# One decoder layer on eight cores: W_o run one slot later, its squares over two banks, values one block per slot

## What was changed

PE's list: `e_tr(p)` and both halves of `wo` move behind the next slot's `pt`; `e_tr(p - 1)` stands ahead of `pv(p)`, `wo(p - 1, 0)` behind `qk(p + 1, 1)`. The projections of a slot are placed anew (three in the first slot of four, two in the others), and `values` makes one block in each slot, four blocks ahead, in bank 5. `pv` moves to bank 0. ACT squares both banks of W_o in one instruction. DVE gives out z two slots late, and `mixT` moves behind the evacuation of the first turns. POOL's list and the late slots follow.

```diff
-CHUNKS = ('k', 'q0', 'q1', 'u3', 'u2', 'u1', 'u0', 'q2', 'q3')
-PARTS = ((('k',), ('q0',), ('q1',), ()), (('u3',), ('u2',), ('u1',), ()), (('u0',), ('v1',), ('q2',), ()), (('q3',), ('v2', 'v3'), ('v4',), ()))
+CHUNKS = ('k', 'q0', 'q1', 'u3', 'u2', 'q2', 'u1', 'q3', 'u0')
+PARTS = (('k', 'q0', 'q1'), ('u3', 'u2', None), ('q2', 'u1', None), ('q3', 'u0', None))
-PARTB = (7, 5, 7, 7)
+PARTB = (7, 5, 7)
+VALB = 5
...
 def pv_bank(p):
-    return PTB if p < LATE else TRB if p == NSLOT - 1 else late_bank(p, 3)
+    return late_bank(p, 3) if LATE <= p < NSLOT - 1 else TRB
...
 mix_pe, p < LATE:
             pt(p, 0)
             pt(p, 1)
             part(0)
             if p > 0:
-                wo(p - 1, 0)
+                e_tr(p - 1)
             pv(p)
+            part(1)
             sample(p)
             qk(p + 1, 1)
+            if p > 0:
+                wo(p - 1, 0)
             sample(p, 4)
             pool_mm(p)
             sample(p, 8)
             if p > 0:
                 wo(p - 1, 1)
             sample(p, 12)
-            part(1)
+            if values_of_slot(p) is not None:
+                values(values_of_slot(p), VALB)
             if norm_of_slot(p) is not None:
                 a_tr(norm_of_slot(p))
             part(2)
             qk(p + 2, 0)
-            e_tr(p)
-            part(3)
...
 mix_act:
-    def g_sq(p, half):
-        act.activation(out=t.sq_out[:], in_=bank(t, st.ring[("wo", p, half)]), func=AF.Square,
-                       accum_out=t.ssq[4 + p % 2][:, half:half + 1]).then_inc(s.g_sq, 1)
+    def g_sq(p):
+        act.wait_ge(s.wo_mm, 2 * p + 2)
+        b = wo_bank(p, 0)
+        act.activation(out=t.sq_out[:].rearrange("p (a b) -> p a b", a=2), in_=t.ps[:, b:b + 2, :], func=AF.Square,
+                       accum_out=t.ssq[4 + p % 2][:, 0:1]).then_inc(s.g_sq, 1)
...
             pt_evac(p)
-            exps(p + 1, 0, (0,))
+            exps(p + 1, 0, (0, 1))
             part(0)
-            exps(p + 1, 0, (1,))
+            f_sq_attn(p)
             if norm_after_slot(p) is not None:
                 a_sq(norm_after_slot(p))
-            if p > 0:
-                g_sq(p - 1, 0)
-            f_sq_attn(p)
+            part(1)
             if p != 10:
                 sample(p)
+            exps(p + 1, 1, (0, 1))
             f_sq_pool(p)
-            exps(p + 1, 1, (0,))
-            exps(p + 1, 1, (1,))
-            mix_in_pool(p)
             if p > 0:
-                g_sq(p - 1, 1)
+                g_sq(p - 1)
             if p == 10:
                 sample(p)
-            part(1)
             sink_exp(p + 1)
-            part(3)
+            mix_in_pool(p)
             part(2)
...
 mix_dve, p < LATE, as it stands after the change (the branches for p of 0, 1, 6 and 11 are left out):
             score(p + 1, 0, 0)
             pt_evac(p)
             score(p + 1, 0, 1)
             recip(p)
             if bi == 0:
                 diff(super_of(B), 3)
             mixT(p - 1)
             attn(p)
             z_out(p - 2)
             score(p + 1, 1, 0)
             score(p + 1, 1, 1)
             a_scale(norm_of_slot(p))
             sample(p)
             a_mean(norm_after_slot(p))
             if sn is not None and bi == 2:
                 diff(sn, 0)
             if sn is not None and bi == 3:
                 diff(sn, 1)
                 diff(sn, 2)
             f_mean(p)
             v_evac(values_of_slot(p))
             g_mean(p - 1)
             a_evac(norm_of_slot(p))
             mix_in_attn(p)
```

More of the change, by code:

```diff
@@ L326, in build_program @@
             t.mixT = sb(s1, "mixT", [128, 8, 128], BF16)
-            t.sq_out = sb(s1, "sq_out", [128, 512], BF16)
+            t.sq_out = sb(s1, "sq_out", [128, D], BF16)
             t.k0m = sb(s1, "k0m", [128, 16], BF16)
@@ L485, in pt_bank @@
         return (TRB, PTB)[half]
-    return (PTB, TRB)[half] if p < LATE else late_bank(p, 2 * half)
+    return (PTB, TRB)[half] if p < LATE else late_bank(p, half)
 LATE = 29
@@ L509, in up_bank @@
         n = 2 * k + hv
-        return late_bank(LATE + n // 4, (1, 4, 5, 6)[n % 4])
+        return late_bank(LATE + n // 4, (2, 4, 5, 6)[n % 4])
     if k < NEARLY:
@@ L585, in mul_unit @@
                        op=ALU.mult).then_inc(s.a_mul, 1)
-def v_column(B):
-    return 128 if B > 4 and (B - 1) % 4 == 2 else 0
 def next_super(p):
@@ L632, in parts_of, with values_of_slot @@
     sn, bi = next_super(p)
-    return (sn, ((), (), (), ())) if sn is None else (sn, PARTS[bi])
+    return (sn, (None, None, None)) if sn is None else (sn, PARTS[bi])
+def values_of_slot(p):
+    B = ORD[p]
+    return B + 4 if 0 < B <= 28 else None
 def mix_pe(pe, t, s, st):
@@ L658, in project, with values @@
         ins.then_inc(s.g_mm, 1)
-    def values(B, bk=None):
+    def values(B, bk):
         sn, bi = super_of(B), (B - 1) % 4
         pe.wait_ge(s.a_xT, B + 1)
[L663 to L668, removed]
+        wait_bank(take_bank(st, ("v", B), bk, *((s.kv_rows, 2) if B == 32 else (s.v_sb, B)))[1])
         c0, c1 = (512, 768) if B == 32 else (640, 768)
-        v0 = v_column(B)
         for c in range(8):
-            ins = pe.matmul(out=bank(t, bk)[:, v0:v0 + c1 - c0], lhsT=t.xT[sn % 2][:, c, bi * 128:(bi + 1) * 128], rhs=t.W_in[:, c, c0:c1],
+            ins = pe.matmul(out=bank(t, bk)[:, 0:c1 - c0], lhsT=t.xT[sn % 2][:, c, bi * 128:(bi + 1) * 128], rhs=t.W_in[:, c, c0:c1],
                             start=(c == 0), stop=(c == 7))
@@ L881, in mix_pe @@
         sn, parts = parts_of(p)
+        units = early_units(p)
         def part(i):
[L884 to L890, removed]
+            if parts[i] is not None:
+                project(sn, parts[i], PARTB[i])
         def up_of(i):
-            if units:
-                up_unit(pe, t, s, st, *units[i])
+            up_unit(pe, t, s, st, *units[i])
         if p < LATE:
@@ L921, in mix_pe @@
             pt(p, 0)
+            pt(p, 1)
             up_of(0)
-            pt(p, 1)
+            e_tr(p - 1)
+            pv(p)
+            up_of(1)
+            qk(p + 1, 1)
             wo(p - 1, 0)
             sample(p)
-            pv(p)
+            up_of(2)
+            pool_mm(p)
+            up_of(3)
             wo(p - 1, 1)
[L928 to L933, removed]
             if p + 2 < NSLOT:
@@ L937, in mix_pe @@
             pt(p, 0)
+            pt(p, 1)
             up_of(0)
-            pt(p, 1)
+            e_tr(p - 1)
+            pv(p)
+            up_of(1)
             wo(p - 1, 0)
-            pv(p)
+            pool_mm(p)
             wo(p - 1, 1)
-            pool_mm(p)
-            up_of(1)
             up_of(2)
@@ L1023, in mix_in_pool @@
                        scale=t.stat[2 + p % 2][:, 3:4]).then_inc(s.mix_p, 1)
-    def g_sq(p, half):
-        if p > 0 or half > 0:
-            act.wait_ge(s.g_sq, 2 * p + half)
-        act.wait_ge(s.wo_mm, 2 * p + half + 1)
-        act.activation(out=t.sq_out[:], in_=bank(t, st.ring[("wo", p, half)]), func=AF.Square,
-                       accum_out=t.ssq[4 + p % 2][:, half:half + 1]).then_inc(s.g_sq, 1)
+    def g_sq(p):
+        if p > 0:
+            act.wait_ge(s.g_sq, p)
+        act.wait_ge(s.wo_mm, 2 * p + 2)
+        b = wo_bank(p, 0)
+        act.activation(out=t.sq_out[:].rearrange("p (a b) -> p a b", a=2), in_=t.ps[:, b:b + 2, :], func=AF.Square,
+                       accum_out=t.ssq[4 + p % 2][:, 0:1]).then_inc(s.g_sq, 1)
     def sample(p):
@@ L1105, in mix_act @@
         sn, parts = parts_of(p)
+        units = early_units(p)
         def part(i):
[L1108 to L1112, removed]
+            if parts[i] is not None:
+                evacuate(sn, parts[i])
         def tap_of(i):
-            if units:
-                tap_unit(act, t, s, *units[i])
+            tap_unit(act, t, s, *units[i])
         if p < LATE:
             pt_evac(p)
-            exps(p + 1, 0, (0,))
+            exps(p + 1, 0, (0, 1))
             part(0)
-            exps(p + 1, 0, (1,))
+            f_sq_attn(p)
             if norm_after_slot(p) is not None:
                 a_sq(norm_after_slot(p))
-            if p > 0:
-                g_sq(p - 1, 0)
-            f_sq_attn(p)
+            part(1)
             if p != 10:
                 sample(p)
+            exps(p + 1, 1, (0, 1))
             f_sq_pool(p)
-            exps(p + 1, 1, (0,))
-            exps(p + 1, 1, (1,))
-            mix_in_pool(p)
             if p > 0:
-                g_sq(p - 1, 1)
+                g_sq(p - 1)
             if p == 10:
                 sample(p)
-            part(1)
             sink_exp(p + 1)
-            part(3)
+            mix_in_pool(p)
             part(2)
@@ L1150, in mix_act @@
             exps(p + 1, 0, (1,))
-            g_sq(p - 1, 0)
             f_sq_attn(p)
-            g_sq(p - 1, 1)
+            tap_of(1)
+            exps(p + 1, 1, (0, 1))
+            tap_of(2)
             f_sq_pool(p)
[L1155 to L1159, removed]
             sink_exp(p + 1)
             tap_of(3)
```

(121 more changed lines are left out.)

## The program it belongs to

```python
h = rms_norm(x, g_pre_mix)
q, k, v, u = mixer_projection(h, w_in, b_in)          # 8 q heads x 64, 2 kv heads x 64, u 512
attn = window_attention_prompt(q, k, v, sinks, slopes)  # itself and 128 positions before, ALiBi, sinks
pool = multiscale_pool(u, 0, w_pool, pool_scale)        # trailing means of 2, 4, 8, 16, minus the token
mix = jnp.concatenate([rms_norm(attn, g_attn_out), rms_norm(pool, g_pool_out)], axis=-1) @ w_o
x = x + rms_norm(mix, g_post_mix)
up = rms_norm(x, g_pre_ffn) @ w_up
x = x + rms_norm(conv_ffn(up_ext, conv_w, conv_b, w_down), g_post_ffn)
```

## Baseline

| what | value |
|---|---|
| median of 3 runs | 1456.5 us (1453.54 to 1665.44) |
| profiled execution, own time | 1454.81 us |
| its span on the slowest core | 1453.6 us |
| PE busy in the span | 1347.1 us (93%) |
| DVE, ACT, POOL busy | 961.2, 796.6, 522.3 us |
| mean granted clock of the cores | 0.983 to 0.986 |
| chain that ended last | PE 75%, issue 7%, DVE 7%, ACT 5%, DMA 3%, POOL 2% |

### Its profile

How to read it: one execution, slowest core, us unless ns; L and a number is a source line. 1 busy time by engine, 2 the same in 40 slices (tenths; PEclk the granted TensorE clock), 3 DMA queues, 4 the chain that set the end, 5 groups by cost and what they waited for, 6 DMA issues and landing times.

```text
span 1453.6 us, 27930 instructions; the slowest of 8 cores (1446.6 to 1453.6 us)
## 1 busy us (share of the span) xinstructions
PE 1347.1 (93%) x8407; PEld 688.5 (47%) x8554; DVE 961.2 (66%) x2067; ACT 796.6 (55%) x1784; POOL 522.3 (36%) x628
## 2 busy tenths in 40 slices
PE   4789897988988989999999999999999999999997
PEld 2445564554544434444444454454454454444454
DVE  3677667777778868277467558648738837846871
ACT  3678676877776655156346335435526616634631
POOL 1543434545545353133223223313313413423321
PEclk9999899999999999999999999999999999999999
DMA  9745444576757599710310220120031040023004
GB/s 268 243 111 132 98 110 116 127 158 156 154 121 133 116 202 174 165 17 1 88 19 11 58 44 15 40 63 15 30 73 16 15 88 15 1 63 47 4 7 68
DMA packets 51089, 122.87 MB, mean 85 GB/s; under 512 B 13969, under 2 KB 23407, under 8 KB 50880
## 3 DMA queue, kind: packets, MB, share of 16 engines
q0 software_dynamic: 21040, 51.29, 22.6%
q1 hardware_dynamic: 29336, 69.66, 15.2%
q10 hardware_dynamic: 568, 0.14, 0.0%
HBM read 104.00 MB, written 37.33 MB: 97 GB/s over the span
## 4 chain that ended last, share of the span: by engine, by line
PE 75%; issue 7%; DVE 7%; ACT 5%; DMA 3%; POOL 2%; DVEq 0%; SPq 0%; ACTq 0%; POOLq 0%
PE ps L538 39%; PE ps L1997 20%; PE ps L657 4%; PE ps L757 4%; ACT P L993 2%; DVE ps L1244 2%; DMA v_prompt<-dd 1%; ACT sq_out L1029 1%; DMA W_up<-w_in 1%; PE ps L847 1%; PE ps L704 1%; PE ps L1976 1%; PE ps L696 1%; PE ps L2011 1%; DVE z L1314 1%
## 5 line engine op out<-in xcount | busy, mean ns | idle before, releaser
L2159 DVE SCALAR_TENSOR_TENSOR act_out<-ps,cwb,act_out 128x510 f32<-128x510 f32 x672 | 461.0, 743 | 157.2 <-ACT act_out L549 155.1
L549 ACT ACTIVATE act_out<-ps,cwb 128x510 f32<-128x510 f32 x352 | 273.5, 777 | 295.6 <-PE ps L538 287.8
L584 POOL TENSOR_TENSOR act_out<-act_out 128x510 bf16<-128x510 f32 x176 | 225.7, 1284 | 418.6 <-ACT act_out L556 418.6
L538 PE MATMUL ps<-xT,W_up 128*128 128x512 bf16 x1500 | 332.1, 380 | 6.6 <-DVE act_out L567 3.1
L1997 PE MATMUL ps<-W_dn,act_out 128*128 128x512 bf16 (+1 forms) x1384 | 307.4, 379 | 1.3
L538 PEld LDWEIGHTS ps<-xT,W_up 128*128 128x128 bf16 x1536 | 150.0, 98 | 184.7 <-issue 6.8
L1997 PEld LDWEIGHTS ps<-W_dn,act_out 128*128 128x128 bf16 (+1 forms) x1408 | 149.6, 107 | 146.2 <-issue 1.3
L1606 POOL TENSOR_TENSOR stat<-stat,mhalf 128x1 f32<-128x1 f32 (+1 forms) x103 | 63.3, 615 | 231.4 <-DVE stat L417 230.9
L993 ACT ACTIVATE P<-ps,nm 128x256 bf16<-128x256 f32 (+2 forms) x264 | 120.6, 477 | 41.2 <-DVE nm L1244 41.0
L538 PE MATMUL ps<-xT,W_in 128*128 128x512 bf16 x624 | 138.6, 379 | 0.8
L538 PE MATMUL ps<-xT,up_pool 128*128 128x512 bf16 x624 | 138.6, 379 | 0.8
(11 more groups left out here) (221 smaller groups left out, 1516.4 us busy)
## 6 DMA issues: line engine op xcount, KB each, us to landing
z<-xp POOLq DMA_DIRECT2D x32, 512.0 KB, 5.9
y_prompt<-z SPq DMA_DIRECT2D x32, 512.0 KB, 3.2
act_out<-xp SPq DMA_DIRECT2D x31, 512.0 KB, 4.4
x_in<-y_prompt SPq DMA_DIRECT2D x28, 512.0 KB, 3.7
y_prompt<-z POOLq DMA_DIRECT2D x24, 512.0 KB, 5.5
W_up<-w_up POOLq DMA_DIRECT2D x16, 384.0 KB, 5.6
W_dn<-w_down POOLq DMA_DIRECT2D x2, 2816.0 KB, 39.6
W_up<-w_in SPq DMA_DIRECT2D x8, 640.0 KB, 15.0
```

Of the source, the lines that this page charges most:

```text
L538: ins = pe.matmul(out=bank(t, bk), lhsT=up_weights(t, hv, j, c), rhs=t.x1nT[:, c, :], start=(c == 0), stop=(c == 7))
L549: act.activation(out=cc_of(t, k, hv)[:, 0:WOUT], in_=bank(t, up_bank(k, hv))[:, 2:512], func=AF.Identity, bias=t.cwb[:, ch, 3:4], scale=t. ...
L584: pool.tensor_tensor(out=t.a_sb[:, j, 0:WOUT], in0=cc_of(t, k, 0)[:, 0:WOUT], in1=cc_of(t, k, 1)[:, 0:WOUT], op=ALU.mult).then_inc(s.a_mul, 1)
L2159: dve.scalar_tensor_tensor(out=c, in0=bank(t, up_bank(k, hv))[:, i:i + WOUT], scalar=t.cwb[:, hv * NJ + j, i:i + 1], in1=c, op0=ALU.mult, ...
```

## Timing with the edit

New time over old: 0.9749, so faster.

The changed kernel takes 1419.3 us (median of 4 runs, 1418.6 to 1420.0) against 1456.5 us: a ratio of 0.9749 with a 95% interval of 0.9732 to 0.9766, so 2.5% faster.

The account below looks back on a forecast made before the run. The prediction took no engine to be at its limit, the mixer's slots being lengthened by hand-overs PE meets in order. Its terms, 31.8 - 7 - 4 + 3 = 24 us less than 1456.5, gave 1433 us, between 1416 and 1454.

Parts of the forecast that it names:

- Which waits go: Mixer slots, PE: waits of second scores 17.1, values product 6.0, mix's turn 4.7 and W_o 4.0 nearly vanish, 31.8 us.
- What a wait costs: Mixer slots, PE: waits counted by their rows, 35.4 us over 370 us, of which 31.8 us should go.
- The norm block in bank 0: Next slot's turns wait on DVE's evacuation behind g_mean: 0.5 us in each of about 20 slots, some 7 us more.
- VectorE and ScalarE near their limit: Mixer slots: DVE and ACT, near 80% busy, would be near 90% in 12.2 us slots; new waits take 4 us off.
- The late slots and the joined squares: End of the mixer and ACT's squares of W_o: joining the squares and the late slots give perhaps 3 us.
- The way to the slower side: Second turns wait for W_o, square, g_mean, norm evacuation: 1.5 us extra in 28 slots, 1474 us; over 2% slower: 0.06.

## Afterwards

### Why the kernel became 37 us faster, and where the prediction was right and wrong

The main cause: TensorE, the busiest engine, no longer stops for the other engines inside a slot. In slots 1 to 28 its waits fell from 44.8 us in 77 places to 17.5 us in 30, and these slots took 42.1 us less; the late slots and the feed-forward layer behind them gave back 7. This needs the new order as a whole. With the turn of mix_in alone put back into its own slot the kernel took 1453.2 us; with the second projection of each slot alone put back behind W_o, 1466.7 us; either gives up all of the gain or nearly so. And the second projection moved ahead of the scores in the kernel before, with nothing else, made it slower, 1471.7 us. Sharing the projections out as 3, 2, 2, 2 in place of 3, 3, 2, 1 is 7 us of the gain (1426.6 us without it). The new place of W_o within its slot, the values at one block a slot and the new order of VectorE's list were not tried apart. W_o of a block ran in the slot behind it before the change too; only its place in that slot is new.

The time lay in the range of the prediction (1416 to 1454 us), near its fast end. The prediction had held a gain within 2% more likely (0.58) than the larger one that came (0.36). Point by point:

- Which waits go. The prediction said that the second scores, the values product, the mix's turn and W_o would stop waiting, for 31.8 us. They fell from 33.7 to 2.7 us. Right, in kind and size.
- What a wait costs. The prediction took 24 us for the whole, the gain was 37. It priced a wait at its idle time alone; this is the term that was sized too small. Each wait on TensorE also cost about 0.17 us of overlap (the second turns, with a row of 0.55 us, came 0.72 us late), which for 47 waits fewer is 8 us.
- The clock was not in the sum at all. The prediction read its busy shares from 340 to 360 us, where the granted clock was 1.00; from 72 to 245 us it was 0.93. From 72 us to slot 29 the mean rose from 0.96 to 0.99. Of the 42.1 us, 27.3 of waiting and 8 of overlap leave 7 for it. The traces bear this out: added up over that stretch, what groups of products took beyond the median length of their kind came to 10.8 to 13.1 us on the cores with complete records before, and to 3.5 to 4.0 us after. No run changed the clock alone.
- The norm block in bank 0. The prediction put this wait at 0.5 us in 20 slots, because VectorE's copy stands behind g_mean, which needs the squares of W_o. It came to 10.0 us in 17 places, and the mechanism is as said: with the two VectorE operations exchanged the rows of this wait fell to 1.4 us and the kernel took 1413.0 us. But its growth was 2.8 us and not 7, for the prediction started from 3.6 us in five places, where the wait was already 7.2 us in 11 in slots 1 to 28: a second row of the same wait, under another tile's name (act_out), was left out.
- VectorE and ScalarE near their limit. The prediction took 4 us off for new waits. Kinds of wait that were not there before sum to 3.9 us (values in bank 5 2.3, z 1.1, the copy of a projection 0.5). So the size is right. That the engines' load is the reason (VectorE 81% and ScalarE 84% busy in these slots) was not tested.
- The late slots and the joined squares. The prediction gave them 3 us of gain. This term had the wrong sign: from slot 29 to the ninth feed-forward unit the time grew by 5.3 us on the slowest cores, at a clock of 0.94 against 0.96. With the old order of the late slots put back, the median of the cores fell from 87.7 to 84.8 us, where it had been 82.2, and no core's VectorE waited for the store of y any longer (5.5 to 7.4 us in the changed kernel). So the new late order costs about 3 us; the cause of the rest is open. The squares were not tried apart.
- The way to the slower side was the second turns waiting 1.5 us more than allowed in each of 28 slots. They wait 0.59 us in the mean, in 17 places.

That the total came as close as it did is in part luck. For slots 1 to 28 the terms give 21 us (31.8 less 7 less 4), half of the 42.1 measured, and the late slots, forecast to gain, took back a part of the surplus.

### What to carry to other kernels

When the busiest engine runs a fixed list and stops in many small places, count the stops as well as their length, and place the long independent products so that each covers the hand-over that would stop the list next. Judge such a reordering as a whole: here one part alone cost 16 us, and the whole without either of two parts was worth 4 us at most. Count what a stop costs beyond its idle time: here the 27 us of waiting that went brought 42 us. After the reordering, read which reader of a bank stands behind an operation that waits for something later; here exchanging two such lines brought a further 6 us. And look at a stretch on all cores before judging it: on the slowest core the old order of the late slots gave back under 1 us, on the other seven 1.4 to 4.2 us.

### What the runs showed of the hardware

TensorE's clock fell behind stops, and in some places without one. In the kernel before, PE's timeline around slot 0 and slot 1:

```profile
65.42 0.58 PE L738 MATMUL ps<-W_pool,dd 128*128 128x128 bf16 x4 [2.33 <-DVE dd L1280]
65.81 3.35 PE L657 MATMUL ps<-act_out,W_in 128*128 128x512 bf16 x8
...
72.95 1.89 PE L657 MATMUL ps<-act_out,W_in 128*128 128x512 bf16 x8
```

After a stop of 2.3 us eight such products took 3.35 us, at the lower of the two levels (1.2 GHz), and 1.89 us a little later at the upper (2.4 GHz). But slow products also stood behind runs of very narrow ones (8 columns, in the decode work) with no stop of size ahead of them:

```profile
148.85 1.06 PE L779 MATMUL ps<-block,W_up 128*128 128x8 f32 x8
...
149.98 1.16 PE L779 MATMUL ps<-block,W_up 128*128 128x8 f32 x8
151.37 3.03 PE L757 MATMUL ps<-W_o,mixT 128*128 128x512 bf16 x7 [0.23 <-issue]
```

In the window from 60 to 240 us core 0 was granted 0.91 before the change and 0.97 after. The Trainium skill, page "TensorE: Matmul & The Clock Gate", section "What's actually happening", holds that the slow clock is the default and that activity releases it; the rows agree in that the clock fell behind stops. So a stop removed can be worth more than its length.

One square over two banks (128x1024) took ACT 1.02 us, and 0.61 us was the time of each of the two that it replaced (128x512).
